# Sharing two PSUM banks between two kinds of transpose, with exp ahead of the copy on ScalarE

### Which function is being tuned?

```python
for i in range(DEPTH):
    h = rms_norm(x, g_mix_pre[i])
    z = h @ w_in[i]                                   # queries, keys, values of A, B and C
    ...
    ya = blocked_attention(q_a, k_a, v_a, A_HEAD_DIM ** -0.5, True, log_f_cum)   # 8 heads
    yb = blocked_attention(qb, kb, vbr, (B_NOPE + B_ROPE) ** -0.5, False)        # 8 heads
    yc = banded_sink_attention(cq, ck, cv, sink[i], rel_bias)                    # 8 heads
    gates = jax.nn.sigmoid(h @ w_gate[i] + b_gate[i])
    ga, gb, gc = jnp.split(gates, 3, axis=-1)
    merged = ga * (ya @ w_branch_a[i]) + gb * (yb @ w_branch_b[i]) + gc * (yc @ w_branch_c[i])
    x = x + rms_norm(merged @ w_out[i], g_mix_post[i])
    ...                                               # MLP and per-layer embedding
```

### What does the change do?

Four things are changed in the code of attention.

- The outputs `ytok` are no longer turned into the bank of OB that their products came from. They take the next of the two banks TBK in turn with the turned probabilities; `transpose_banks` lists who has which, and `hold` makes TensorE wait for the reader of the last tenant. OB is left with the products of the values, and TensorE's wait there is for `ytok_ready` and no more for `y_lo`.
- TensorE waits for the four evacuations of vA (`wide_empty`) at step 0 of A and no more at step 2.
- On ScalarE, within a step, the exponential of head s now comes ahead of the `PT` copy of head s-2.
- On VectorE, both halves of a branch chunk are gated after the chunk (in `post`); the first half was gated within the chunk's slot, ahead of the attention steps of its last two places.

```diff
--- before.py
+++ after.py
@@ -165,6 +165,19 @@
 def done(n, t, h=1):
 
     return PARTS * n + t + 1 + (h if t == TB - 1 else 0)
+
+
+def transpose_banks():
+
+    out, n = {}, 0
+    for s in range(ATT_STEPS):
+        if 2 <= s <= STEPS + 1:
+            out[("pt", s - 2)] = n % 2
+            n += 1
+        if s >= 5 and (s - 5) % H == H - 1:
+            out[("y", (s - 5) // H)] = n % 2
+            n += 1
+    return out
 
 
 def att_steps(n_chunks, local, k=None):
@@ -428,6 +441,7 @@
     def aux_bank(L, i):
         return AB[(L * NAUX + i) % 2]
 
+    tbank = [transpose_banks()] * 3
     block = nc.Block()
     block.__enter__()
 
@@ -726,6 +740,8 @@
                 if t < TB - 1:
                     ins.then_inc(block_full.sem, 1)
 
+        taken = {}
+
         def attention(L, a, s):
             n = STEPS * a
 
@@ -736,6 +752,7 @@
                 if a < 2:
                     pe.wait_ge(g_empty.sem, g_empty.at(L, G_BASE[(ST_A, ST_A + 6)[a]]))
                 if a == 0:
+                    pe.wait_ge(wide_empty.sem, wide_empty.at(L, 4))
                     pe.wait_ge(nf_placed.sem, nf_placed.at(L, 16 * H))
                     pe.wait_ge(ones_set.sem, ones_set.at(L, 1))
                 else:
@@ -761,11 +778,8 @@
             if 2 <= s <= STEPS + 1:
                 u = s - 2
                 i = u // H
-                b = TBK[u % 2]
-                if a == 0 and u == 0:
-                    pe.wait_ge(wide_empty.sem, wide_empty.at(L, TB))
-                if u >= 2:
-                    pe.wait_ge(pt_ready.sem, pt_ready.at(L, n + u - 1))
+                b = TBK[taken["n"] % 2]
+                hold(L, a, ("pt", n + u))
                 pe.wait_ge(exp_done.sem, exp_done.at(L, n + u + 1))
                 src, nb = Pr[u % 2], (i + 1 if a != 1 else min(i + 1, 2))
                 c0 = P if (a == 1 and i == 0) else 0
@@ -776,7 +790,7 @@
                 u = s - 3
                 i, h = u // H, u % H
                 if h == 0 and (a > 0 or i >= 2):
-                    pe.wait_ge(y_lo.sem, y_lo.at(L, TB * a + i - 1))
+                    pe.wait_ge(ytok_ready.sem, ytok_ready.at(L, TB * a + i - 1))
                 pe.wait_ge(pt_ready.sem, pt_ready.at(L, n + u + 1))
                 tiles = range(i + 1) if a != 1 else range(max(i - 1, 0), i + 1)
                 for b_, j in enumerate(tiles):
@@ -787,11 +801,21 @@
                 ins.then_inc(pv_done.sem, 1)
             if s >= 5 and (s - 5) % H == H - 1:
                 i = (s - 5) // H
-                b = OB[i % 2]
+                b = TBK[taken["n"] % 2]
+                hold(L, a, ("y", TB * a + i))
                 pe.wait_ge(ytok_ready.sem, ytok_ready.at(L, TB * a + i + 1))
                 for j in range(4):
                     ins = pe.transpose(b[:, P * j:P * j + P], ytok[:, P * j:P * j + P], ident)
                 ins.then_inc(yt_full.sem, 1)
+
+        def hold(L, a, what):
+
+            last = taken["held"][taken["n"] % 2]
+            if last is not None:
+                t, k = (pt_ready, last[1]) if last[0] == "pt" else (y_lo, last[1])
+                pe.wait_ge(t.sem, t.at(L, k + 1))
+            taken["held"][taken["n"] % 2] = what
+            taken["n"] += 1
 
         def slot(L, c, att=None, beside=None):
 
@@ -906,6 +930,7 @@
                     pe.transpose(b[:, V_CW0:V_CW0 + 88], vraw[0:88, 1, :], ident[0:88, 0:88])
                     pe.transpose(b[:, V_CW2:V_CW2 + 88], vraw[0:88, 2, :], ident[0:88, 0:88]).then_inc(aux_full.sem, 1)
             for a, c0, c1 in STAGES:
+                taken["held"], taken["n"] = [None, None], 0
                 for c in range(c0, c1):
                     slot(L, c, (a, c0, c1 - c0))
             slot(L, ST_LAT)
@@ -1047,15 +1073,6 @@
 
         def attention(L, a, s):
             n = STEPS * a
-            if 2 <= s <= STEPS + 1:
-                u = s - 2
-                i = u // H
-                w = P * (i + 1 if a != 1 else min(i + 1, 2))
-                if a > 0 or u >= 2:
-                    act.wait_ge(pv_done.sem, pv_done.at(L, n + u - 1))
-                act.wait_ge(t_full.sem, t_full.at(L, n + u + 1))
-                act.activation(PT[u % 2][:, 0:w], TBK[u % 2][:, 0:w], ACT.Copy
-                               ).then_inc(pt_ready.sem, 1)
             if s < STEPS:
                 i, h = s // H, s % H
                 nk = P * (i + 1) if a != 1 else (P if i == 0 else 192)
@@ -1071,12 +1088,21 @@
                 if a == 1 and h == H - 1:
                     act.wait_ge(sd_ready.sem, sd_ready.at(L, i + 1))
                     act.activation(es[:, i % 2, :], sd[:, i % 2, :], ACT.Exp).then_inc(es_ready.sem, 1)
+            if 2 <= s <= STEPS + 1:
+                u = s - 2
+                i = u // H
+                w = P * (i + 1 if a != 1 else min(i + 1, 2))
+                if a > 0 or u >= 2:
+                    act.wait_ge(pv_done.sem, pv_done.at(L, n + u - 1))
+                act.wait_ge(t_full.sem, t_full.at(L, n + u + 1))
+                act.activation(PT[u % 2][:, 0:w], TBK[tbank[a][("pt", u)]][:, 0:w], ACT.Copy
+                               ).then_inc(pt_ready.sem, 1)
             if s >= 5 and (s - 5) % H == H - 1:
                 i = (s - 5) // H
                 y = 1 if a == 1 else 0
                 act.wait_ge(yt_full.sem, yt_full.at(L, TB * a + i + 1))
                 act.activation(yh[y][:, :, P * i:P * i + P],
-                               OB[i % 2][:, :].rearrange("p (f t) -> p f t", f=4), ACT.Copy
+                               TBK[tbank[a][("y", i)]][:, :].rearrange("p (f t) -> p f t", f=4), ACT.Copy
                                ).then_inc(y_hi.sem, 1)
 
         def post(L, c):
@@ -1477,7 +1503,7 @@
                 y = 1 if a == 1 else 0
                 dve.wait_ge(y_hi.sem, y_hi.at(L, TB * a + i + 1))
                 dve.tensor_tensor(yl[y][:, :, P * i:P * i + P],
-                                  OB[i % 2][:, :].rearrange("p (f t) -> p f t", f=4),
+                                  TBK[tbank[a][("y", i)]][:, :].rearrange("p (f t) -> p f t", f=4),
                                   yh[y][:, :, P * i:P * i + P].bitcast(F32), ALU.subtract).then_inc(y_lo.sem, 1)
 
         def latent_lo(L, j):
@@ -1514,16 +1540,6 @@
                 dve.scalar_tensor_tensor(out=ml[:, m, :], in0=merged[:, m, :], scalar=0.5,
                                          in1=mh[:, m, :].bitcast(F32), op0=ALU.mult, op1=ALU.subtract
                                          ).then_inc(m_lo.sem, 1)
-
-        def gated(L, c, j):
-
-            kind, m = CHUNKS[c]
-            br, mm = int(kind[6]), 2 * m + j
-            dve.wait_ge(th_ready.sem, th_ready.at(L, KT * br + mm + 1))
-            b = take(L, c, j)
-            dst = merged[:, mm, :] if br == 0 else th[j][:, :]
-            dve.scalar_tensor_tensor(out=dst, in0=th[j][:, :], scalar=1.0, in1=b[:, :], op0=ALU.add,
-                                     op1=ALU.mult).then_inc(g_empty.sem, 1)
 
         def post(L, c):
 
@@ -1587,7 +1603,15 @@
                 b = take(L, c)
                 dve.tensor_tensor(th[m % 2][:, :], b[:, :], rb[:, :], ALU.mult).then_inc(g_empty.sem, 1)
             elif kind[:6] == "branch":
-                gated(L, c, 1)
+                br = int(kind[6])
+                for j in range(2):
+                    mm = 2 * m + j
+                    dve.wait_ge(th_ready.sem, th_ready.at(L, KT * br + mm + 1))
+                    b = take(L, c, j)
+                    dst = merged[:, mm, :] if br == 0 else th[j][:, :]
+
+                    dve.scalar_tensor_tensor(out=dst, in0=th[j][:, :], scalar=1.0, in1=b[:, :], op0=ALU.add,
+                                             op1=ALU.mult).then_inc(g_empty.sem, 1)
             elif kind in ("zq", "zkv"):
                 j = m if kind == "zq" else 4 + m
                 if j >= 2:
@@ -1665,12 +1689,7 @@
             for s in soon:
                 attention(L, att[0], s)
             lo(L, c + 1)
-            late = [s for q in range(6, KT) for s in att_steps(att[2], c - att[1], q)] if steps else []
-            for s in steps[len(soon):len(steps) - len(late)]:
-                attention(L, att[0], s)
-            if kind[:6] == "branch":
-                gated(L, c, 0)
-            for s in late:
+            for s in steps[len(soon):]:
                 attention(L, att[0], s)
```

### What does the profiler show before the change?

How to read it: one execution, slowest core, us unless ns; L and a number is a source line. 1 busy time by engine, 2 the same in 40 slices (tenths; PEclk the granted TensorE clock), 3 DMA queues, 4 the chain that set the end, 5 groups by cost and what they waited for, 6 DMA issues and landing times. The chain is left out here.

```text
span 1969.4 us, 25861 instructions
## 1 busy us (share of the span) xinstructions
PE 1934.1 (98%) x9269; PEld 1593.0 (81%) x9269; DVE 1081.1 (55%) x1896; ACT 834.0 (42%) x1417; POOL 107.1 (5%) x85
## 2 busy tenths in 40 slices
PE   8999999999999999999999999999999999999997
PEld 6888887888878888888868888878888788888886
DVE  5444446445477777425674444555445777773266
ACT  4254436543344444314433544455433544442243
POOL 0000000101101111000000000001110011110000
PEclk9999999999999999999999999999999999999999
DMA  5411242213513333332343112421144133333322
GB/s 156 113 40 47 65 97 75 65 43 125 175 32 102 99 95 99 103 111 97 84 124 96 33 54 65 97 76 59 51 150 137 52 98 96 96 97 118 98 84 75
DMA packets 256979, 176.17 MB, mean 89 GB/s; under 512 B 52180, under 2 KB 240880, under 8 KB 256624
## 3 DMA queue, kind: packets, MB, share of 16 engines
q1 hardware_dynamic: 256744, 174.70, 30.2%
q10 hardware_dynamic: 136, 0.16, 0.1%
HBM read 170.44 MB, written 4.36 MB: 89 GB/s over the span
## 5 line engine op out<-in xcount | busy, mean ns | idle before, releaser
L602 PE MATMUL psum<-xnh,wh 128*128 128x512 f32 (+1 forms) x1424 | 573.0, 402 | 7.3 <-DVE kC L1576 2.3
L1307 DVE TENSOR_TENSOR wl<-raw,wh 128x1024 fp32r<-128x1024 f32 (+1 forms) x276 | 363.6, 1317 | 368.9 <-ACT wh L1002 368.2
L602 PE MATMUL psum<-xnh,wl 128*128 128x512 f32 (+1 forms) x1424 | 556.9, 391 | 0.0
L602 PE MATMUL psum<-xnl,wh 128*128 128x512 f32 (+1 forms) x1424 | 556.2, 391 | 0.0
L1002 ACT ACTIVATE wh<-raw 128x1024 fp32r<-128x1024 f32 (+1 forms) x276 | 290.3, 1052 | 422.3 <-PE psum L602 413.1
L602 PEld LDWEIGHTS psum<-xnh,wh 128*128 128x128 f32 (+1 forms) x1424 | 267.3, 188 | 64.9 <-issue 14.9
L602 PEld LDWEIGHTS psum<-xnh,wl 128*128 128x128 f32 (+1 forms) x1424 | 266.6, 187 | 58.9 <-issue 0.5
L602 PEld LDWEIGHTS psum<-xnl,wh 128*128 128x128 f32 (+1 forms) x1424 | 267.3, 188 | 49.9 <-issue 0.2
L1057 ACT ACTIVATE PT<-psum 128x256 f32<-128x256 f32 (+3 forms) x192 | 78.5, 409 | 176.0 <-PE psum L773 175.3
L1450 DVE CUSTOM_DVE_ANT_0 Sp<-psum,ptok 128x128 f32<-128x128 f32 (+3 forms) x128 | 62.5, 489 | 116.2 <-issue 59.5
L602 PE MATMUL psum<-wh,fh 128*128 128x512 f32 x288 | 112.0, 389 | 0.0
(11 more groups left out here) (248 smaller groups left out, 2873.4 us busy)
## 6 DMA issues: line engine op xcount, KB each, us to landing
raw<-in_w_up_dram SPq DMA_DIRECT2D x88, 512.0 KB, 3.7
raw<-in_w_gate_dram SPq DMA_DIRECT2D x48, 512.0 KB, 3.7
raw<-in_w_down_dram SPq DMA_DIRECT2D x44, 512.0 KB, 3.5
raw<-in_w_in_dram SPq DMA_DIRECT2D x40, 512.0 KB, 3.8
raw<-in_w_out_dram SPq DMA_DIRECT2D x16, 512.0 KB, 3.6
raw<-in_w_ple_gate_dram SPq DMA_DIRECT2D x16, 512.0 KB, 3.6
raw<-in_w_in_dram SPq DMA_DIRECT2D x16, 256.0 KB, 3.3
raw<-in_w_branch_a_dram SPq DMA_DIRECT2D x8, 512.0 KB, 3.3
```

Source lines behind the costliest of these rows:

```text
L602: ins = pe.matmul(out, left, right, start=start and n == 0, stop=stop and n == 2)
L1307: dve.tensor_tensor(low[:, 0:n], raw[(L * NCH + c) % RAW][:, 0:n], hi[:, 0:n].bitcast(F32), ALU.subtract).then_inc(w_lo.sem, 1)
```

### What were the times without the change?

| | |
|---|---|
| median of 3 runs | 1971.17 us (1970.99 to 1974.09) |
| profiled execution, its own time | 1971.17 us |
| span of that profile | 1969.4 us |
| TensorE matmul busy | 1934.1 us, 98% of the span |
| TensorE weight load busy | 1593.0 us, 81% |
| VectorE busy | 1081.1 us, 55% |
| ScalarE busy | 834.0 us, 42% |
| GpSimd busy | 107.1 us, 5% |
| granted TensorE clock, mean | 0.997 |
| `PT` copies of ScalarE (L1057) | 192, 409 ns each on average, 128x128 ones 272 ns |
| `wh` halves of ScalarE (L1002) | 276, 1052 ns each |
| `wl` halves of VectorE (L1307) | 276, 1317 ns each |

### Did it help?

Run time went up by 0.97%.

The changed kernel takes 1990.31 us (median of 6 runs, 1989.58 to 1990.96), the kernel before, beside it, 1971.08 us (6 runs, 1969.61 to 1974.09): 19.2 us more, a ratio of 1.0097 with a 95% interval of 1.0084 to 1.0110. The profiled execution took 1991.26 us, its span is 1989.5 us.

A forecast was written before the change was run, and what follows sets the result against it. TensorE was taken to bound the kernel; stalls of 10 us a layer, 20 in both, were cut to 16 us, giving a forecast of 1987 us, range 1975 to 2004, slower with chance 0.85.

The forecast's parts named there:

- the banks set free: Attention stages: freeing the OB banks and the wait for `y_lo` can give back almost nothing, since TensorE hardly waits.
- The first wait in the attention with the forget gate (A): Products of head 0, started at 92.41 before, would wait for the late copy to about 94.5: a 2.1 us stall.
- The wait in the first query block of the latent attention (B): Products at 344.48 would wait behind exponential and copy to about 345.6: 1.1 us.
- four chunks: Forget-gate attention, per layer: four chunks would lose 1.2 us each on average, 5 us, an estimate.
- the closely packed steps: First two blocks of the forget-gate attention: closely packed steps would lose 1 us per layer, an estimate.
- B was given as 3 us: Latent attention, per layer: four chunks would lose 0.8 us each, 3 us, an estimate.
- the sliding window (C): Sliding-window attention: a loss of 1 us per layer, an estimate.
- the vA wait: Start of forget-gate attention: waiting earlier for the vA evacuations, which end at 89.20, adds 0.3 us per layer.
- The sum of 10 us a layer: All attention stages: the estimated stalls total 10 us per layer, 20 us in both.
- the discount: Both layers: a late step leaves the next ones slack, so 20 us was taken as 16 us.
- The later gating of the first half: VectorE: gating the first half later moves work off the last steps, costing or giving under 1 us.
- The strongest way to not slower: Attention steps: delayed copies find unseen slack; time stays within 3 us, at 1973 us; chance within 0.2% 0.12, faster 0.03.

### Why was the prediction right?

The main cause: on ScalarE the copy of the turned probabilities of head s-2 out of PSUM stands behind the exponential of head s, which waits for a maximum that stands in VectorE's queue behind the low half of a weight chunk. TensorE needs the copy one step later and stands still. With that one reorder in the kernel before, it took 1990.56 us against 1971.73 us for the kernel before beside it, about as much as with the whole change (1990.31 us against 1971.08); with it undone in the changed kernel, 1976.57 us. By these two runs the order is worth 14 to 19 us of the 19.2, and the other three parts up to 4.8.

- The forecast said that TensorE sets the time and hardly waits in attention, so the banks set free can't pay. This held: matmul count and shapes are the same, and with the outputs turned into their own banks again the changed kernel took 1990.32 us for 1990.31. The sharing has a cost, which the forecast left out: TensorE waits 0.61 us in each layer for the reader of the turned output. It costs no time beside the late copy, since without it the same step waits 0.80 us for its copy.
- The first wait in the attention with the forget gate (A) was forecast as 2.1 us, the products starting at about 94.5 us. Measured: a wait of 2.11 us, start at 94.88, of which 0.4 us is the earlier wait for the evacuations of vA. With the low half cut to 0.23 us the wait was 1.17 us, which shows the chain through VectorE.
- The wait in the first query block of the latent attention (B) was forecast as 1.1 us. The steps behind it are 1.13 us later than those ahead of it.
- Sizes per layer: A was given as 5 us for four chunks and 1 us for the closely packed steps of its start. Measured: 6.6 us, in four waits as said, but otherwise made up. The wait in the first chunk put the steps 3.5 us late, of which some 1.6 us is a granted clock of 0.52 for 3.5 us; the other three put them 1.1, 0.55 and 1.05 us late, and the packed steps gave 0.1 us. The low clock was not foreseen, and by luck it made good for the packed steps. B was given as 3 us and measured 2.4, the sliding window (C) as 1 us and measured 1.4, the vA wait as 0.3 us and measured 0.4. The sum of 10 us a layer was 10.8.
- The step that failed is the discount: 20 us for two layers were cut to 16, for a late step was to leave the next ones slack. No step caught up. Behind each wait in A the scores keep their lateness (5.21 us at the eleventh step, 5.26 us at the seventeenth), because TensorE issues without a gap between the waits (it was busy 75.89 of 76.00 us in a stretch of A before the change) and so has nothing to catch up with. Undiscounted, the forecast would have been 1991 us, and the time was 1990.31. That it comes so close is in part luck: the two layers were 21.6 us late in the profiled execution, 3.2 us of it by the low clock behind the first wait, and 1.6 us came back elsewhere because the profile before had a stretch of low clock, after its first layer's residual, that the profile after has not. Without the clock the waits make 18.4 us, still more than the 16.
- The later gating of the first half was given less than 1 us either way; this term was too small. Its waits of 0.28 and 0.17 us in each layer, and what stood behind them, made C and B 0.9 us longer in the first layer and 1.1 us in the second, 2.0 us by the trace. In the time, with the early gating put back, only 0.7 us is seen (1989.65 us), within the spread, and at a slightly lower mean clock (0.995 to 0.996 for 0.996 to 0.997).
- The strongest way to not slower was that the late copies find slack and the time stays at 1973 us. It did not come about. Even with ScalarE's order put back the kernel took 1976.57 us, 4.8 more than before.

The costs don't add: the reorder alone costs 18.8 us and the rest alone 4.8, together 19.2. Of the 4.4 us too many, about 2 are overlap, for in the third block of A and at the eleventh step of B two parts make the same steps wait (1.0 us in the first layer). Some 2 to 3 us, an estimate, are clock: the reorder alone ran at a mean of 0.994 to 0.995 and the changed kernel at 0.996 to 0.997. Why is not settled. Nor is it settled when the clock falls: kept busy through the first wait, TensorE had its full clock behind it and reached the last scores 3.1 us sooner, but the clock fell elsewhere and the kernel took 1990.03 us.

### What carries over to other kernels?

When one engine serves two stages of a software pipeline, put first the work whose input is already there and whose consumer comes soonest; an instruction that waits for another engine's queue hands that whole queue's delay to all that stands behind it. Count the slack of every handover in the distance of the steps where they are shortest (0.92 us between the first scores of A here, against a low half of 1.23 us in the queue), not by the engine's busy share, which was 42% (ScalarE) and 55% (VectorE) before the change. On an engine that sets the time and issues without gaps, no stall of this case was won back by the steps behind it: take the sum of the stalls without a discount.

### What did the runs show of the hardware?

- An idle of 2.11 us on TensorE can be followed by 3.5 us at a granted clock of about 0.5: matmuls of 128x512 then start every 0.43 us and not every 0.23, twelve in a stretch that else holds twenty-one. With eight matmuls put in the idle it stayed at 1.00 in both layers. The Trainium skill, in "TensorE: Matmul & The Clock Gate", Part 1, has the clock at two levels, 1.2 and 2.4 GHz, set by how busy TensorE has been recently; the traces agree, with a granted clock of 1.00 or about 0.5 and the matmuls 0.23 or 0.43 us apart.
- The fall is not certain. The same wait of 2.11 us occurs eight times in the profiles of four kernels (the changed one, the reorder alone, own banks, early gating; two layers each), and five of them were followed by the low clock, once for 6.8 us (early gating, second layer, 0.51). The Trainium skill, in the same section, calls the number of slow matmuls with which a kernel starts "run-variable"; behind this wait it varies too, from none to twenty-two.
- The time follows the mean granted clock within one kernel: with own banks for the outputs it took 1988.28 us at 0.998 and 1992.24 us at 0.995.
- Short stalls hide in the rows of busy time: TensorE's busy time rose by 8.2 us with no matmul more, by slower matmuls and by gaps shorter than the overlap of two of them. The distance between the starts of like instructions shows both.
